# A hybrid decoder step on one core: U rows gathered one slot earlier, and cache pages laid over 32 partitions

## The chip, the core and the metric

The kernel runs on one core of one Trainium2 chip. The metric is the device time of one launch in microseconds: a median of 2755.46 over 3 runs (2750.58 to 2759.26). Everything is float32.

## What is computed

One layer for a prompt of 512 tokens (four tiles of 128) and a sample batch of 8 sequences x 4 tokens (one tile of 32 rows, called PT). Two parts of it matter here. The sample tokens attend to 4096 cached positions each, in 32 pages of 128 positions per sequence, by stick-breaking weights. And each token picks 16 of 16384 experts for each of 8 heads; an expert is a row of 1024 numbers in table U and one in table V.

```
def sb_attend(q, k, v, q_pos, k_pos, bias):
    z = jnp.einsum('bqhd,bkhd->bhqk', q.astype(F32), k.astype(F32)) * (q.shape[-1] ** -0.5)
    z = z + bias.astype(F32)[None, :, None, None]
    log_not = jnp.where(mask, jax.nn.log_sigmoid(-z), 0.0)
    suffix = lax.cumsum(log_not, axis=3, reverse=True) - log_not
    a = jnp.where(mask, jnp.exp(jax.nn.log_sigmoid(z) + suffix), 0.0)
    return jnp.einsum('bhqk,bkhd->bqhd', a, v.astype(F32))

def peer_block(h, w_q, sub_keys, u_tab, v_tab):
    ...
    e = ...   # 16 experts for each token and head, from two top-16 lists
    g = jax.nn.softmax(top, axis=-1)
    u = u_tab[e]
    act = jax.nn.gelu(jnp.einsum('thkd,td->thk', u, h).astype(F32))
    return jnp.einsum('thk,thkd->td', (g * act).astype(h.dtype), v_tab[e])
```

## The kernel before

There are two strands of work in one program. **The expert strand** is cut into 34 slots: slot i is one head of one prompt tile (8 slots per tile, 32 in all), and the last two slots are the sample tile's. A slot needs 128 x 16 rows of U and as many of V. They are fetched by GpSimd with indirect DMAs, 16 for U and 16 for V, each of 128 rows x 4 KB into one of 16 ring buffers (`ring[j]`). VectorE multiplies a U buffer with the token rows and sums it to one number per row (`dve_dots`, L2038); from the 16 numbers it makes the coefficients (`dve_weights`, L2049 to L2061, with an exponential on ScalarE, `act_gelu`, L2104, in its middle; L2056 is the first operation behind it). TensorE then multiplies each V buffer with its coefficients and adds into PSUM (`pe_weigh`, L2117, four buffers for each a of 0 to 3). `dve_topk` picks the experts of slot i+2 on VectorE; TensorE and ScalarE turn the index into place (`pe_turn_index`, L2084; `act_keep_index`, L2092).

GpSimd's program is the order of gathers: for slot i the 16 V gathers, the j-th after the j-th dot product of slot i has read its buffer (`u_used`); then the 16 U gathers of slot i+1, four at a time as a weighing of slot i has read its four V buffers (`v_used`). In the last slot of a tile it also loads the next tile's token rows (`load_h_rows`, L2125): 16 DMAs of 32 rows x 4 KB, each into 32 partitions.

**The mixer strand** is everything else: norms, projections, attention, retention, merging, in stages that are named by letters (N Q A R T G M O K) for the groups of tiles [0], [1, 2], [3, PT]; then stage D, the cached attention of the sample tile, and M O K for it; then the gates of the five tiles. Its weights are loaded by SyncE. Each engine runs the mixer strand between the pieces of the expert strand in an order that is fixed when the program is built: every piece of both strands has a due time in slots. `mixer.until(s)` emits all mixer pieces that are due by s, and `STAGE_TIMES` spreads the stages: groups 1 and 2 over slots -0.3 to 14.2, D over 14.25 to 26, M O K after it until 29.95, the gates over the rest (`GATE_SLOT`). In before, the weighing of slot i is due at i+0.1 to i+0.4, the dot products of slot i+1 at i+0.2 to i+0.84.

**Stage D** works in 64 units of four pages; four units are a period. SyncE reads a page number (L2178) and issues the page's DMA (L2183), 256 KB from `cache_k` or `cache_v`: partition p holds position p of the page, 2 KB, and the four pages of a unit lie side by side (`dst[:, k, :]`). TensorE transposes keys (`turn_keys`, L794), ScalarE copies them out of PSUM (`keep_keys`, L1258), TensorE computes the scores of 32 queries with four pages into four blocks of 32 partitions (L805). VectorE and ScalarE form the weights (Zd, Cd, Ad; 128 x 512 per period). TensorE transposes these in four pieces (`turn_weights`, L850), ScalarE copies them to `AdT` (`keep_weights`, L1296), and TensorE multiplies them with the value pages (`weigh_values`, L865).

## Time and profile before

| | |
|---|---|
| median of 3 runs | 2755.46 us |
| the profiled execution's own time | 2745.58 us, its span 2743.5 us |
| TensorE matmuls busy | 1814.7 us (66%) |
| VectorE busy | 1276.4 us (47%) |
| ScalarE busy | 497.6 us (18%) |
| GpSimd busy | 1296.6 us (47%) |
| DMA | 913.48 MB, mean 333 GB/s |
| gathers and token rows (queue 0) | 580.99 MB |
| SyncE's loads and stores (queue 1) | 324.59 MB |

Busy times are sums of the instructions' durations; DMA's busy share is a mean over the core's 16 DMA engines of the time that their packets took; where they are full it comes out at 1.02 to 1.03. The profile is one execution, the median is of other ones. "TensorE's clock" is what the chip granted, as a part of full speed: 0.80 over the whole span.

### The profile page before, as it was taken

What the parts mean: (1) busy time and instruction counts of PE and PEld (TensorE: products, weight loads), DVE (VectorE), ACT (ScalarE), POOL (GpSimd) and SP (SyncE); (2) the same over time, 40 slices, a digit from 0 to 9 for tenths busy, and PEclk for the clock granted to TensorE, in tenths of its full rate; (3) what the DMA queues carried; (4) which work ended last, traced back from release to release, by engine and by line L of the source; (5) the groups of instructions that cost most, each with busy time, mean ns of one, the idle gap of its engine ahead of it and who ended that gap; (6) DMA issues with size and microseconds to landing.
All of it is one profiled execution on the core that took longest, in us unless ns stands there. A gap on an engine that the chain in (4) does not pass through costs nothing.

```text
span 2743.5 us, 31504 instructions
## 1 busy us (share of the span) xinstructions
PE 1814.7 (66%) x10482; PEld 864.7 (32%) x10482; DVE 1276.4 (47%) x3210; ACT 497.6 (18%) x1061; POOL 1296.6 (47%) x1172
## 2 busy tenths in 40 slices
PE   6987687898965934787556666556665643364747
PEld 3443343343433412222233343333333310011212
DVE  1106664535354664644435354244342554664551
ACT  2112221101121100211122222222221200011121
POOL 0014634425545563645464542345235567876760
PEclk8998899999986965898878777767776766587878
DMA  6888958889968897999899999899899999999992
GB/s 210 279 263 308 388 182 337 312 302 368 396 241 293 314 359 270 367 355 398 340 347 380 383 342 343 322 397 355 316 350 356 361 402 386 384 405 405 346 375 79
DMA packets 338178, 913.48 MB, mean 333 GB/s; under 512 B 36865, under 2 KB 46242, under 8 KB 337378
## 3 DMA queue, kind: packets, MB, share of 16 engines
q0 software_dynamic: 160512, 580.99, 56.0%
q1 hardware_dynamic: 175250, 324.59, 33.2%
q10 hardware_dynamic: 2256, 5.90, 0.6%
q8 instruction: 85, 1.39, 0.2%
q14 instruction: 75, 0.61, 0.1%
HBM read 894.82 MB, written 16.52 MB: 332 GB/s over the span
## 4 chain that ended last, share of the span: by engine, by line
DMA 26%; PE 16%; POOL 8%; SPq 6%; issue 5%; DVE 4%; ACT 1%; DVEq 0%; ACTq 0%; POOLq 0%
DMA arena<-in_cache_v_dram 10%; POOL arena L2128 8%; DMA arena<-in_cache_k_dram 4%; SPq L2178 3%; PE ps L467 3%; SPq L2183 3%; PE ps L2117 3%; DMA arena<-in_peer_w_q_dram 3%; PE ps L794 2%; PE ps L1108 2%; DMA arena<-in_peer_u_dram,arena 2%; DMA arena<-in_peer_v_dram,arena 2%; PE ps L865 2%; DMA out_ret_sample_dram<-arena 2%; DMA arena<-in_w_in_dram 1%
## 5 line engine op out<-in xcount | busy, mean ns | idle before, releaser
L2128 POOL DMA_INDIRECT arena<-in_peer_u_dram,arena x544 | 615.3, 1131 | 994.2 <-PE ps L2117 804.8
L2038 DVE CUSTOM_DVE_ANT_0 arena<-arena 128x1024 f32<-128x1024 f32 x544 | 656.0, 1223 | 544.3 <-DMA arena<-in_peer_u_dram,arena 536.3
L467 PE MATMUL ps<-arena 128*128 128x512 f32 (+1 forms) x1472 | 686.9, 620 | 85.5 <-DMA arena<-in_peer_w_q_dram 30.9
L2128 POOL DMA_INDIRECT arena<-in_peer_v_dram,arena x544 | 640.6, 1178 | 202.9 <-issue 163.4
L467 PEld LDWEIGHTS ps<-arena 128*128 128x128 f32 (+1 forms) x1472 | 275.5, 193 | 471.0 <-issue 343.2
L2117 PE MATMUL ps<-arena 128*32 128x512 f32 x2176 | 322.3, 715 | 146.5 <-DMA arena<-in_peer_v_dram,arena 124.2
L794 PE MATMUL ps<-arena 128*128 128x128 f32 x1024 | 195.8, 353 | 209.5 <-DMA arena<-in_cache_k_dram 155.2
L794 PEld LDWEIGHTS ps<-arena 128*128 128x128 f32 x1024 | 154.8, 182 | 298.9 <-DMA arena<-in_cache_k_dram 158.5
L865 PE MATMUL ps<-arena 128*32 128x512 f32 x512 | 101.5, 876 | 152.6 <-DMA arena<-in_cache_v_dram 152.6
L1258 ACT ACTIVATE arena<-ps 128x512 f32<-128x512 f32 x256 | 143.4, 593 | 282.8 <-PE ps L794 282.5
L2117 PEld LDWEIGHTS ps<-arena 128*32 128x32 f32 x2176 | 71.5, 124 | 327.3 <-issue 300.9
L2125 POOL DMA_DIRECT2D arena<-h_for_experts x80 | 40.6, 523 | 188.4 <-DMA h_for_experts<-arena 188.4
L686 PE MATMUL ps<-arena 128*128 128x128 f32 (+1 forms) x360 | 57.6, 301 | 99.3 <-DVE arena L1920 34.5
L2056 DVE TENSOR_SCALAR arena<-arena 128x16 f32<-128x16 f32 x34 | 5.9, 175 | 219.1 <-ACT arena L2104 219.1
L805 PE MATMUL ps<-arena 128*32 128x128 f32 x2048 | 100.6, 360 | 1.3 <-ACT arena L1258 0.7
L686 PEld LDWEIGHTS ps<-arena 128*128 128x128 f32 (+1 forms) x360 | 46.1, 163 | 140.3 <-issue 66.9
L805 PEld LDWEIGHTS ps<-arena 128*32 128x32 f32 x2048 | 74.2, 145 | 20.8 <-issue 9.4
L1108 PE MATMUL ps<-arena 128*128 128x512 f32 (+1 forms) x160 | 72.1, 604 | 0.0
L865 PEld LDWEIGHTS ps<-arena 128*32 128x32 f32 x512 | 13.0, 129 | 173.8 <-DMA arena<-in_cache_v_dram 152.1
L2092 ACT ACTIVATE arena<-ps 128x16 int32<-128x16 f32 x34 | 6.3, 184 | 295.5 <-PE ps L2084 295.5
L477 PE MATMUL ps<-arena 128*32 128x512 f32 x288 | 50.6, 640 | 13.0 <-DMA arena<-in_w_a_up_dram 13.0
L1904 DVE TENSOR_TENSOR arena<-ps,arena 128x512 f32<-128x512 f32 (+1 forms) x20 | 13.7, 687 | 88.2 <-PE ps L467 88.2
(214 smaller groups left out, 1636.8 us busy)
## 6 DMA issues: line engine op xcount, KB each, us to landing
arena<-in_w_in_dram SPq DMA_DIRECT2D x156, 512.0 KB, 7.5
arena<-in_cache_k_dram SPq DMA_DIRECT2D x256, 256.0 KB
arena<-in_cache_v_dram SPq DMA_DIRECT2D x256, 256.0 KB
arena<-in_peer_w_q_dram SPq DMA_DIRECT2D x64, 512.0 KB, 12.6
arena<-in_w_out_dram SPq DMA_DIRECT2D x32, 512.0 KB, 10.1
arena<-in_w_b_up_dram SPq DMA_DIRECT2D x24, 512.0 KB, 6.6
arena<-h_for_experts POOLq DMA_DIRECT2D x80, 128.0 KB, 13.4
arena<-in_peer_u_dram,arena POOLq DMA_INDIRECT x544, 9.4
```

Source lines behind the costliest of these rows:

```text
L467: last = pe.matmul(bank[0:rows(t), :], x[:, c, cs], weight(pe, g.no, name, c), start=(c == 0), stop=(c == nd - 1))
L686: last = pe.transpose(bank[:, k * P:k * P + n], src[0:n, k * P:(k + 1) * P], ident[0:n, 0:n])
L794: last = pe.transpose(ps[:, hp % 2, k * P:(k + 1) * P], KP[i % 2][:, k, hp * P:(hp + 1) * P], ident)
L805: last = pe.matmul(ps[32 * k:32 * k + 32, 2, r * P:(r + 1) * P], Qb[:, p // 2 % 2, hp, :], KPT[:, r % 2, hp, k * P:(k + 1) * P], start=(hp ...
L865: last = pe.matmul(ps[32 * k:32 * k + 32, 3, :], AdT[:, r, 32 * k:32 * k + 32], VP[i % 2][:, k, :], start=(m == 0 and r == 0 and k > 0), s ...
L1108: last = pe.matmul(bank[0:n, :], XT[:, c, 0:n], WG[k][:, c, :], start=(c == 0), stop=(c == DC - 1))
L1258: act.activation(KPT[:, i % 2, hp, :], ps[:, hp % 2, :], ACT.Copy).then_inc(keys_kept, 1)
L2038: dve.tensor_tensor_reduce(ring[j], ring[j], HREP[:, g, :], 1.0, 0.0, ALU.mult, ALU.add, A16[:, p, 4 * g + a:4 * g + a + 1]).then_inc(u_us ...
L2117: last = pe.matmul(ps[32 * g:32 * g + 32, V_SUM + n, :], DG[:, p, 4 * g + a, :], ring[4 * a + g][:, n * 512:(n + 1) * 512], start=(first_o ...
L2128: pool.indirect_dma_start(ring[j], None, table, bass.IndirectOffsetOnAxis(ap=IDX[:, i % 2, 4 * g + a:4 * g + a + 1], axis=0)).then_inc(row ...
L2178: return sp.value_load(table[0:1, at:at + 1], min_val=0, max_val=ins["cache_k"].shape[1] - 1)
L2183: sp.dma_start(dst[:, k, :], pages[bass.ds(page(u // 4, u % 4, k), 1)].rearrange("a p d -> p (a d)")).then_inc(landed, 16)
```

## The change

Three things change together.

- **Order of the expert strand.** U rows of slots 0 and 1 are gathered first; then, for each slot i, the V rows of slot i, the j-th after the j-th dot product of slot i+1, and the U rows of slot i+2 after the weighings of slot i. The ring still has 16 buffers. The index has three buffers in place of two. The weighing of slot i is due at i+0.5 to i+0.95, behind the turning of the index of i+2. The sum of a tile is added one slot later, and the last gate's due times move to 33.97 to 34.2. The last slot's V rows wait for the weighings of the slot before it.
- **Cache pages.** Page k of a unit goes to partitions 32k to 32k+31: partition 32k+m holds positions 4m to 4m+3, one run of 8 KB. ScalarE's key copy writes the columns back into page order, every fourth element at a time.
- **Turning of the weights.** TensorE's four transposes and ScalarE's copy per period go. ScalarE's exponential writes `Ad` in another column order, and VectorE turns each 32x32 block in one instruction. Semaphores that followed from the removed steps are replaced.

```
...
 GATE_ORDER = [0, 1, 2, 3, PT]
-GATE_SLOT = {0: (30.1, 31.0), 1: (31.0, 32.0), 2: (32.0, 32.9), 3: (32.9, 33.5), PT: (33.7, 33.9)}
+GATE_SLOT = {0: (30.1, 31.0), 1: (31.0, 32.0), 2: (32.0, 32.9), 3: (32.9, 33.5), PT: (33.97, 34.2)}
 PARTS_OF_TIME = [([(0, s) for s in "NQARTGMOK"], -2.0, -1.0), ([(1, "N")], -0.98, -0.92), ([(1, s) for s in "QARTGMOK"], -0.3, 5.95),
...
         EG = small(2, 2, TOPK)
-        IDX = small(2, TOPK).bitcast(I32)
+        IDX = small(3, TOPK).bitcast(I32)
         GP, G16, A16 = small(2, TOPK), small(2, TOPK), small(2, TOPK)
...
                 if b:
-                    pe.wait_ge(w_kept, 2 * b - 1)
+                    pe.wait_ge(zn_put, b)
                 pe.wait_ge(q_block, 2 * b + 2)
...
                 if b:
-                    pe.wait_ge(w_kept, 2 * b)
+                    pe.wait_ge(an_kept, b)
                 pe.transpose(ps[0:NS, 4, P:P + NS], An[0:NS, :], ident[0:NS, 0:NS]).then_inc(an_turned, 1)
...
                 if p:
-                    pe.wait_ge(w_kept, p)
+                    pe.wait_ge(carry_put, p)
                 if p + 1 < PERIODS:
...
-            def turn_weights(p):
-                b, m = p // 2, p % 2
-                pe.wait_ge(w_put, p + 1)
-                if m:
-                    if b + 1 < DECB:
-                        pe.wait_ge(zn_put, b + 2)
-                else:
-                    pe.wait_ge(an_kept, b + 1)
-                for r in range(4):
-                    last = pe.transpose(ps[:, 4, r * P:(r + 1) * P], Ad[:, r * P:(r + 1) * P], ident)
-                last.then_inc(w_turned, 1)
...
                 pe.wait_ge(o_copied, b + 1)
-                pe.wait_ge(w_kept, min(2 * b + 3, PERIODS))
+                if b:
+                    pe.wait_ge(o_kept, 2 * b)
                 for hp in range(HP):
...
                     weigh_values(p - 2, r)
-                if r == 3 and 1 <= p <= PERIODS:
-                    turn_weights(p - 1)
                 if u + 1 < 4 * PERIODS:
...
                     act.wait_ge(keys_turned, HP * i + hp + 1)
-                    act.activation(KPT[:, i % 2, hp, :], ps[:, hp % 2, :], ACT.Copy).then_inc(keys_kept, 1)
+                    dst = KPT[:, i % 2, hp, :].rearrange("p (n e) -> p e n", e=4)
+                    act.activation(dst, ps[:, hp % 2, :].rearrange("p (e n) -> p e n", e=4), ACT.Copy).then_inc(keys_kept, 1)
...
                 if p:
-                    act.wait_ge(w_turned, p)
+                    act.wait_ge(w_kept, p)
                 want_exp(act)
-                act.activation(Ad, Cd, ACT.Exp).then_inc(w_put, 1)
-            def keep_weights(p):
-                act.wait_ge(w_turned, p + 1)
-                if p:
-                    act.wait_ge(values_used, 4 * p)
-                act.activation(AdT.rearrange("p r n -> p (r n)"), ps[:, 4, :], ACT.Copy).then_inc(w_kept, 1)
+                dst = Ad.rearrange("p (r e m) -> p r m e", r=4, e=4)
+                act.activation(dst, Cd.rearrange("p (r m e) -> p r m e", r=4, e=4), ACT.Exp).then_inc(w_put, 1)
...
                     keep_new_weights(p // 2)
-                if r == 3 and 1 <= p <= PERIODS:
-                    keep_weights(p - 1)
                 if u + 1 < 4 * PERIODS:
...
+            def turn_weights(p):
+                dve.wait_ge(w_put, p + 1)
+                if p:
+                    dve.wait_ge(values_used, 4 * p)
+                dve.transpose(AdT.rearrange("p r n -> p (r n)"), Ad).then_inc(w_kept, 1)
...
                         new_sums(p // 2)
+                if r == 3 and 1 <= p <= PERIODS:
+                    yield when(g.no, "D", u + 1.45)
+                    turn_weights(p - 1)
                 if r == 3 and p < PERIODS:
...
+        def u_landed(i):
+            return 16 * max(2 * i, 1)
+        def v_landed(i):
+            return 16 * min(2 * i + 3, 2 * SLOTS)
...
                     dve.wait_ge(hrep_in[g], 64 * (blk + 1))
-                dve.wait_ge(row_in[j], i * 32 + 16)
+                dve.wait_ge(row_in[j], u_landed(i))
                 dve.tensor_tensor_reduce(ring[j], ring[j], HREP[:, g, :], 1.0, 0.0, ALU.mult, ALU.add,
...
             for g in range(4):
-                pe.wait_ge(row_in[4 * a + g], i * 32 + 32)
+                pe.wait_ge(row_in[4 * a + g], v_landed(i))
             for n in range(2):
...
         def gather(pool, table, i, j, g, a):
-            pool.indirect_dma_start(ring[j], None, table, bass.IndirectOffsetOnAxis(ap=IDX[:, i % 2, 4 * g + a:4 * g + a + 1], axis=0)
+            pool.indirect_dma_start(ring[j], None, table, bass.IndirectOffsetOnAxis(ap=IDX[:, i % 3, 4 * g + a:4 * g + a + 1], axis=0)
                                     ).then_inc(row_in[j], 16)
...
                     for k in range(4):
-                        sp.dma_start(dst[:, k, :], pages[bass.ds(page(u // 4, u % 4, k), 1)].rearrange("a p d -> p (a d)")).then_inc(landed, 16)
+                        rows_ = pages[bass.ds(page(u // 4, u % 4, k), 1)].rearrange("a (m e) d -> (a m) (e d)", e=4)
+                        sp.dma_start(dst[32 * k:32 * k + 32].rearrange("p e d -> p (e d)"), rows_).then_inc(landed, 16)
...
                     gather(pool, u_rows, 0, j, g, a)
+                pool.wait_ge(idx_put, 4)
+                for j, (g, a) in enumerate(U_ORDER):
+                    pool.wait_ge(u_used, j + 1)
+                    gather(pool, u_rows, 1, j, g, a)
                 for i in range(SLOTS):
-                    ends = last_of(i) and i + 1 < SLOTS
+                    ends = last_of(i + 1) if i + 2 < SLOTS else False
                     if ends:
-                        t = BLOCKS[BLOCK_OF[i] + 1][0]
+                        t = BLOCKS[BLOCK_OF[i + 1] + 1][0]
                         pool.wait_ge(h2_stored, 16 * GROUPS[LATE_IN[t]].ln)
                     for j, (g, a) in enumerate(V_ORDER):
-                        pool.wait_ge(u_used, i * 16 + j + 1)
+                        if i + 1 < SLOTS:
+                            pool.wait_ge(u_used, (i + 1) * 16 + j + 1)
+                        elif j % 4 == 0:
+                            pool.wait_ge(v_used, 4 * (i - 1) + j // 4 + 1)
                         gather(pool, v_rows, i, j, g, a)
...
                             load_h_rows(pool, t, j // 4)
-                    if i + 1 < SLOTS:
-                        pool.wait_ge(idx_put, 2 * (i + 1) + 2)
+                    if i + 2 < SLOTS:
+                        pool.wait_ge(idx_put, 2 * (i + 2) + 2)
                         for j, (g, a) in enumerate(U_ORDER):
...
                                 pool.wait_ge(v_used, 4 * i + j // 4 + 1)
-                            gather(pool, u_rows, i + 1, j, g, a)
+                            gather(pool, u_rows, i + 2, j, g, a)
...
                 for i in range(SLOTS):
+                    if i + 2 < SLOTS:
+                        mixer.until(i + 0.45)
+                        pe_turn_index(pe, i + 2)
                     for a in range(4):
-                        mixer.until(i + 0.1 + 0.1 * a)
+                        mixer.until(i + 0.5 + 0.15 * a)
                         pe_weigh(pe, i, a)
-                    if i + 2 < SLOTS:
-                        mixer.until(i + 0.5)
-                        pe_turn_index(pe, i + 2)
-                mixer.until(SLOTS)
+                mixer.until(SLOTS + 1)
...
                         mixer.until(i + 0.2 + 0.04 * j)
-                        if j == 10 and last_of(i):
-                            dve_add(dve, i)
+                        if j == 1 and i and last_of(i - 1):
+                            dve_add(dve, i - 1)
                     mixer.until(i)
...
                         dve_dots(dve, i + 1, between)
-                    else:
-                        dve_add(dve, i)
-                mixer.until(SLOTS)
+                mixer.until(SLOTS - 0.05)
+                dve_add(dve, SLOTS - 1)
+                mixer.until(SLOTS + 1)
...
                         act_softmax(act, i + 2)
+                        mixer.until(i + 0.45)
+                        act_keep_index(act, i + 2)
+                    if i and last_of(i - 1) and BLOCK_OF[i - 1] < PT - 1:
+                        e = BLOCKS[BLOCK_OF[i - 1]][0]
                         mixer.until(i + 0.5)
-                        act_keep_index(act, i + 2)
-                    if last_of(i) and t < PT - 1:
-                        mixer.until(i + 0.65)
-                        act.wait_ge(x_added, 2 * BLOCK_OF[i] + 2)
-                        act.dma_start(xd[t * P:(t + 1) * P, :], XB).then_inc(xb_stored, 16)
+                        act.wait_ge(x_added, 2 * BLOCK_OF[i - 1] + 2)
+                        act.dma_start(xd[e * P:(e + 1) * P, :], XB).then_inc(xb_stored, 16)
                     if t and t != PT and i == BLOCKS[BLOCK_OF[i]][1][0] + 2:
```

The rows below are the engines' instruction lists as built, with line, operation, result and operand, shape and count. First GpSimd's start, before: L2128 is a gather of 128 rows, L2125 a load of token rows.

```order
L2125 DMA arena<-h_for_experts 32x1024 x16
L2128 DMA arena<-in_peer_u_dram,arena 128x1024 x16
L2128 DMA arena<-in_peer_v_dram,arena 128x1024 x16
L2128 DMA arena<-in_peer_u_dram,arena 128x1024 x16
L2128 DMA arena<-in_peer_v_dram,arena 128x1024 x16
```

The same place now (the gather is at L2127):

```order
L2124 DMA arena<-h_for_experts 32x1024 x16
L2127 DMA arena<-in_peer_u_dram,arena 128x1024 x32
L2127 DMA arena<-in_peer_v_dram,arena 128x1024 x16
L2127 DMA arena<-in_peer_u_dram,arena 128x1024 x16
L2127 DMA arena<-in_peer_v_dram,arena 128x1024 x16
```

A second set of 16 U gathers stands ahead of the first V gathers, and every later U set is one slot further on.

Second, TensorE in the attention stage of group 1, before: L2117 is the weighing, L2084 the index, L744, L756, L758 and L770 are the attention's scores, suffix sums and outputs.

```order
L2117 MATMUL ps<-arena 32x512 x24
L354 MATMUL ps<-arena 1x1
L2084 MATMUL ps<-arena 32x8 x16
L744 MATMUL ps<-arena 128x128 x16
L756 MATMUL ps<-arena 128x512 x2
L758 MATMUL ps<-arena 128x512
L744 MATMUL ps<-arena 128x128 x6
L770 MATMUL ps<-arena 64x128 x8
L756 MATMUL ps<-arena 128x512 x2
L758 MATMUL ps<-arena 128x512
L744 MATMUL ps<-arena 128x128 x6
L770 MATMUL ps<-arena 64x128 x8
```

The same place now (weighing L2116, index L2083):

```order
L2083 MATMUL ps<-arena 32x8 x16
L2116 MATMUL ps<-arena 32x512 x8
L744 MATMUL ps<-arena 128x128 x16
L2116 MATMUL ps<-arena 32x512 x8
L756 MATMUL ps<-arena 128x512 x2
L758 MATMUL ps<-arena 128x512
L744 MATMUL ps<-arena 128x128 x6
L2116 MATMUL ps<-arena 32x512 x8
L770 MATMUL ps<-arena 64x128 x8
```

Three weighings stood in one row and no other until the stage's end; now they are spread through the stage, behind the index.

Third, TensorE in stage D where a period's weights were turned, before: L794 turns keys, L805 is scores, L836 and L839 the carry, L865 the values, L850 the turning of weights.

```order
L836 MATMUL ps<-arena 128x1
L839 MATMUL ps<-arena 128x1
L865 MATMUL ps<-arena 32x512 x4
L794 MATMUL ps<-arena 128x128 x16
L805 MATMUL ps<-arena 32x128 x16
L865 MATMUL ps<-arena 32x512 x4
L850 MATMUL ps<-arena 128x128 x4
L794 MATMUL ps<-arena 128x128 x16
```

The same place now (values L853):

```order
L836 MATMUL ps<-arena 128x1
L839 MATMUL ps<-arena 128x1
L853 MATMUL ps<-arena 32x512 x4
L2116 MATMUL ps<-arena 32x512 x8
L794 MATMUL ps<-arena 128x128 x16
L805 MATMUL ps<-arena 32x128 x16
L853 MATMUL ps<-arena 32x512 x4
L2116 MATMUL ps<-arena 32x512 x8
```

The four transposes are gone, the carry stays, and a weighing stands where it was due later in the slot.

## Rows read from the trace of the kernel before

**Rows 1.** The page, part 2: DMA's busy tenths in 40 equal slices of the span.
```profile
DMA  6888958889968897999899999899899999999992
```

**Rows 2.** Busy time by stage: us, engines busy (instructions), granted clock, DMA share, GB/s.
```profile
0.00:215.00 215.00, 176.75 (x474) 84.15 (x475) 28.46 (x64) 38.28 (x76) 8.15 (x20) 0.93 0.77 257
215.00:1350.00 1135.00, 849.48 (x3838) 386.90 (x3840) 596.57 (x1510) 191.97 (x399) 557.33 (x496) 0.86 0.87 325
1350.00:2205.00 855.00, 511.81 (x4786) 304.08 (x4782) 375.32 (x973) 206.43 (x435) 387.11 (x352) 0.73 0.97 353
2205.00:2745.00 540.00, 276.68 (x1402) 89.53 (x1394) 276.06 (x667) 60.87 (x151) 344.02 (x304) 0.74 0.91 346
```

**Rows 3.** GpSimd's waits in 215 to 1350: line, what it waited for, us, times, longest.
```profile
POOL arena L2128 <- PE ps L2117: 375.5, 31, 37.6
```

**Rows 4.** The three slices of 50 us with the least DMA, columns as in rows 2.
```profile
350.00:400.00 50.00, 38.86 (x196) 20.27 (x197) 30.34 (x82) 9.26 (x18) 14.29 (x13) 0.90 0.34 114
750.00:800.00 50.00, 36.38 (x175) 16.74 (x174) 23.64 (x68) 13.51 (x26) 9.14 (x10) 0.83 0.52 188
1050.00:1100.00 50.00, 25.47 (x163) 11.52 (x163) 27.32 (x81) 0.61 (x3) 13.96 (x12) 0.64 0.64 221
```

**Rows 5.** VectorE's and TensorE's waits in 215 to 1350.
```profile
DVE arena L2038 <- DMA arena<-in_peer_u_dram,arena: 196.7, 92, 27.4
DVE arena L2056 <- ACT arena L2104: 131.5, 15, 30.9
PE ps L2117 <- DMA arena<-in_peer_v_dram,arena: 34.6, 5, 10.9
```

**Rows 6.** VectorE's longest wait in 1350 to 2205.
```profile
DVE arena L2038 <- DMA arena<-in_peer_u_dram,arena: 161.3, 87, 15.6
```

**Rows 7.** The chain of work that ended last, 1350 to 2205, by line.
```profile
by line: DMA arena<-in_cache_v_dram 32.4%; DMA arena<-in_cache_k_dram 11.6%; SPq L2178 10.3%; SPq L2183 8.7%; PE ps L794 7.8%; issue 7.4%; PE ps L865 5.4%; PE ps L2117 3.8%; PE ps L805 2.4%; DMA arena<-in_peer_u_dram,arena 2.1%; ACT arena L
```

**Rows 8.** Loads with 128 partitions beside gathers, columns as in rows 2.
```profile
1450.00:1455.00 5.00, 2.63 (x47) 2.03 (x44) 4.82 (x10) 1.61 (x3) 4.08 (x4) 1.00 1.03 402
```

**Rows 9.** GpSimd in order of time: the 32-partition loads of h rows (start, us, line, count).
```profile
2556.64 2.04 POOL L2125 DMA_DIRECT2D arena<-h_for_experts  x4
...
2579.06 2.04 POOL L2125 DMA_DIRECT2D arena<-h_for_experts  x4
```

**Rows 10.** Before, during and after these loads, columns as in rows 2.
```profile
2200.00:2564.00 364.00, 160.54 (x974) 48.25 (x974) 213.97 (x533) 27.60 (x81) 260.60 (x220) 0.71 1.02 396
2564.00:2594.00 30.00, 21.26 (x78) 7.62 (x78) 9.74 (x40) 6.74 (x16) 24.21 (x32) 0.71 1.03 292
2594.00:2640.00 46.00, 26.86 (x126) 10.38 (x127) 24.70 (x48) 8.20 (x19) 33.37 (x30) 0.78 1.03 399
```

**Rows 11.** DMA in 2260 to 2300: GB/s per us; 32-partition loads (KB, us to landing).
```profile
GB/s 410 410 401 406 422 397 426 397 422 381 360 176 240 252 397 408 393 404 401 406 399 399 401 399 406 412 387 408 295 238 266 254 340 397 406 404 406 399 397 412
arena<-sample_merge SPq DMA_DIRECT2D x2, 128.0 KB, 6.4
arena<-in_x_sample_dram SPq DMA_DIRECT2D x1, 128.0 KB, 22.7
```

**Rows 12.** Groups of instructions in 1350 to 2205: count, busy us, mean ns, idle before.
```profile
L1258 ACT ACTIVATE arena<-ps 128x512 f32<-128x512 f32 x256 | 143.4, 593 | 282.8 <-PE ps L794 282.5
L1296 ACT ACTIVATE arena<-ps 128x512 f32<-128x512 f32 x15 | 9.0, 598 | 57.9 <-PE ps L850 57.9
L1716 DVE TENSOR_TENSOR_SCAN arena<-arena 128x512 f32<-128x512 f32 x16 | 19.6, 1224 | 0.5
L850 PE MATMUL ps<-arena 128*128 128x128 f32 x60 | 13.5, 366 | 0.0
```

**Rows 13.** SyncE issues cache pages: start, us, line, count; all key pages, KB each.
```profile
1358.52 8.11 SPq L2183 DMA_DIRECT2D arena<-in_cache_k_dram  x8
arena<-in_cache_k_dram SPq DMA_DIRECT2D x256, 256.0 KB
```

**Rows 14.** The last V rows' matmuls on the chain.
```profile
2697.05 5.33 PE ps L2117 x48
```

More of the change, by code:

```diff
@@ L589, in bass_decoder_step @@
             sem("d_" + n) for n in ("logits", "ln", "total", "carry", "carry_kept", "argument"))
-        w_put, w_turned, w_kept, values_used, o_copied, o_turned, o_kept = (
-            sem("d_" + n) for n in ("weights", "weights_turned", "weights_kept", "values_used", "o_copied", "o_turned", "o_kept"))
+        w_put, w_kept, values_used, o_copied, o_turned, o_kept = (
+            sem("d_" + n) for n in ("weights", "weights_turned", "values_used", "o_copied", "o_turned", "o_kept"))
         r_rot = sem("r_rotated")
@@ L2091, in act_keep_index @@
             src = ps[:, 5, 0:32].rearrange("p (g c a) -> p g c a", g=4, c=2)
-            act.activation(IDX[:, p, :].rearrange("p (g a) -> p g a", g=4), src[:, :, 0, :], ACT.Copy).then_inc(idx_put, 1)
+            act.activation(IDX[:, i % 3, :].rearrange("p (g a) -> p g a", g=4), src[:, :, 0, :], ACT.Copy).then_inc(idx_put, 1)
             act.activation(GP[:, p, :].rearrange("p (g a) -> p g a", g=4), src[:, :, 1, :], ACT.Copy).then_inc(idx_put, 1)
@@ L2438, in _ @@
                         load_xb(t)
-                mixer.until(SLOTS)
+                mixer.until(SLOTS + 1)
 _INS = ["x_prompt", "x_sample", "cache_k", "cache_v", "state_ret", "page_table", "p_prompt", "p_sample",
```

## The prediction

> **What bounds the kernel now.** I read the page's DMA row first [rows 1]: 8 and 9 in nearly every slice, so the question in each stage is whether the DMA engines are full. The table by stage answers it [rows 2]; a full stretch shows a share of 1.02 to 1.03 and 396 to 402 GB/s [rows 8, 10].
>
> - 215 to 1350 us (mixer groups 1 and 2 beside slots 0 to 14): share 0.87, TensorE busy 849 of 1135 us. Neither is full. GpSimd waited 375.5 us in 31 waits for TensorE's weighing matmuls (L2117), 37.6 us in the longest [rows 3], and the DMA engines drained: 0.34, 0.52 and 0.64 in the worst slices [rows 4]. In this stretch the order of the work is the bound.
> - 1350 to 2205 us (the cache stage D): share 0.97. The chain is 44% loads of cache pages, and 19% SyncE's own work on them [rows 7]. This stage is bound by DMA: 353 GB/s x 855 us = 302 MB.
> - 2205 us to the end: share 0.91 over all, 1.02 until 2564 [rows 2, 10]. Bound by DMA up to the last gates.
>
> The sum is made against the profiled execution's own 2745.6 us (span 2743.5 and 2.1 around it). That is 10 us under the median of the runs, 2755.5; I add these 10 us at the end.
>
> **Part 1, the order of gathers.** No byte is added. Before, the weighing of slot i stands at i+0.1 to i+0.4 of TensorE's order and needs slot i's coefficients, which VectorE finishes only after the last dot product and an exponential on ScalarE. VectorE waited 131.5 us in 15 waits for that exponential (L2056), 196.7 us for U rows, and TensorE 34.6 us for V rows [rows 5]. After, the coefficients are half a slot old when the weighing starts, U rows are in flight before the previous V rows, and the four weighings are spread over i+0.5 to i+0.95, so the stretch of TensorE's order without one falls from 0.7 to 0.55 slot. What does not change: sixteen buffers, and each still goes U, dot, V, weigh, U.
> What it can give: with the DMA engines full, 215 to 1350 would take 0.87/1.03 x 1135 = 959 us, a gain of 176, and that is the far end. The other end is 0 or a little below, as V rows of slot i now wait for dot products of slot i+1, and TensorE waits for those rows with mixer work queued behind it: at worst it gets the 197 us of waits that VectorE had, of which TensorE, 75% busy, passes on perhaps a third, +65. The three worst slices lack 0.69, 0.51 and 0.39 of 50 us, 80 us in all [rows 4]. They come from long pieces of mixer work in TensorE's order ahead of a weighing, and spreading removes such a gap only in part: I take half, and a little for the smaller gaps: -45. In D and after, DMA is full and the new order has nothing to fill: 0.
> At the end there is a new wait: V(33) has its buffers only after the weighing of slot 32, where before it followed its own dot products. The last weighings ran at 2697 [rows 14] with the gate's 40 us behind them. Sixteen more gathers wait for one landing: 0 to +15, I take +5, since the gate of tile 3 lies beside it.
>
> **Part 2, cache pages over 32 partitions.** 512 pages of 256 KB [rows 13] are 134.2 MB. Before, a page is 128 rows of 2 KB over all partitions; beside gathers that runs at 402 GB/s at a share of 1.03 [rows 8]. After, it is 32 rows of 8 KB into partitions 32k to 32k+31. The trace has such loads, in small number, and they are dear:
>
> - GpSimd's h rows, 32 partitions x 4 KB, four blocks in turn as the pages will be. Sixteen were issued from 2556.6 to 2581 [rows 9]. In 2564 to 2594 the engines were as busy as ever (1.03) but moved 292 GB/s, with 396 before and 399 behind [rows 10]. 30 us x 292 = 8.76 MB; without the 2.10 MB of h rows 6.66 MB, 16.8 us at 396. So 13.2 us went to 2.10 MB: 159 GB/s, 2.5 times the usual price.
> - SyncE's own: two loads of 128 KB (L2298, L2299) near 2267. The row per microsecond falls from 405 to 360, 176, 240, 252 [rows 11]: 592 KB not moved for 262 KB loaded, 3.3 times the price. Near 2288 a second pair (x_sample and a gain row over 32 partitions) does the same: 295, 238, 266, 254, 340. The seven low values average 246 GB/s for everything in flight, gathers too.
>
> So a 32-partition load slows the engines that work for others as well. How much of D it covers sets the price. (a) If pages are always under way, all 302 MB move at 246: 1228 us, +373. (b) If an engine alternates one 8 KB page row with one 4 KB gather row, pages are two thirds of 246, 164 GB/s; some 130 MB of them fall into D and take 793 us, carry 65 MB of gathers, and the other 107 MB take 270 at 396: 1063 us, +208. Ends: 0 if engines spread themselves so over different blocks that they never meet, and +505 if pages cost what h rows did (134.2 MB at 159 is 844 us, at 396 it is 339). I take +255, nearer to (b), because slots throttle gathers and pages together but queued pages let some engines be at blocks 0 and 1 while others are at 2 and 3.
>
> The row shows that the reach of a load matters, and one rule speaks to it. The Trainium skill (SBUF — State Buffer, "Door 1: The DMA port swizzle") says that 32 adjacent partitions reach 8 of 16 ports, 218 instead of 436 GB/s, and that two loads on different halves gain only 6% over one. By that rule the pages take 616 instead of 308 us, +308, and the total would be 3023 for the runs; it leaves little to engines that spread. The trace agrees in sign, and its small loads cost more than the rule's factor of two.
>
> **Part 3, the cheap edits in D.** TensorE loses 16 x 4 transposes (60 took 13.5 us), ScalarE 16 copies (15 took 9.0) [rows 12]; both engines wait for DMA there: 0. VectorE gets 16 turnings of 128x512; its 128x512 operations take up to 1.22 us [rows 12], 20 us at most, and it waited 161 us for U rows [rows 6]: 0. If part 2 costs nothing this cover stays. ScalarE's wait before the removed copy (57.9 us, for values weighed and weights turned) moves to VectorE, with logits and dot products queued behind it, and V gathers wait for those: 0 to +58, I take 0, for pages are later still. ScalarE's 256 key copies (593 ns) now write every fourth element; if that doubled them it is +152 us of an engine busy 206 of 855: hidden in a longer D, up to +50 in a short one. SyncE's issue costs 1.01 us a page (8.11 for 8) [rows 13] and may fall to half with fewer rows: 0 to -40 (L2183 is 8.7% of D's chain), I take 0, since pages queue at the engines anyway.
>
> Sum: 2745.6 - 45 + 5 + 255 = 2960.6; with the 10 us for the runs, **2970 us**.
>
> **The rivals.**
> 1. The pages are free and the order gains; the result is faster. Mechanism: SyncE issues a page in 1.01 us and a landing takes some ten, so eight or more pages are queued, two blocks in each half, and engines drift apart until each port is served evenly. It decides from the point where D keeps its 353 GB/s. For it: queued pages are many, the small loads measured were few. Against: h rows were queued just so, four blocks in turn, and still cost 2.5 times. Time: 2745.6 - 45 + 5 + 10 = 2716; with a gain of 130 instead of 45 it is 2630.
> 2. Pages cost all that h rows did: +505 instead of +255: 3220. For: the lone pairs were even dearer. Against: 8 KB rows alternate with gathers on another queue, which halves their weight in time.
> 3. The order loses: TensorE waits for V rows in place of VectorE for U rows (+65), and spreading makes the pages cheap (+0 to +100): 2755 + 65 + 50 = 2870 without the gain of part 1, and down to 2755 where the two parts cancel.
>
> **How the numbers follow.** Forecast (2850 to 3110): 0.48. Rival 2 (3110 and above): 0.16. Rival 1 (2610 to 2747): 0.22. Rival 3: 0.14, of which 0.05 within 0.3% of before (about what a measurement of this kernel can tell from no change) and 0.09 slower. Faster 0.22, same 0.05, slower 0.73. The likeliest case alone is 2850 to 3110. For 8 in 10 I leave out the stronger half of rival 2 above 3190 and the stronger gains of rival 1 below 2690.
>
> **What would show it.** Right: in D the DMA share stays near 1.0 while GB/s falls from 353 to about 270, D takes about 1100 us, packets of pages take long, and the slot time there grows from 73 to 94 us; before D, GpSimd's 375 us of waits fall and the worst slices rise. The page step is wrong if D keeps 350 GB/s or more; the order step is wrong if 215 to 1350 does not shorten, and its reason is wrong if VectorE's waits for U rows stay. If both D's rate and 215 to 1350 are as before, rival 3's cancelling is out too, and the change did nothing.

## The result and the profile after

The changed kernel took 3054.1 us (3039.5 to 3062.0, 4 runs) against 2753.0 (2748.6 to 2759.3, 4 runs): ratio 1.109, 95% interval 1.105 to 1.113. The profiled execution's own time is 3052.9 us, its span 3050.8. The forecast was 2970, the likeliest case alone 2850 to 3110.

The busy time by stage of the kernel after, cut where its stage D begins and ends (columns as in [rows 2]):

```profile
215.00:1360.00 1145.00, 853.87 (x3829) 388.77 (x3827) 594.09 (x1533) 193.65 (x403) 572.85 (x496) 0.86 0.87 322
1360.00:2549.00 1189.00, 545.14 (x4848) 297.08 (x4848) 398.63 (x1001) 315.28 (x419) 389.31 (x378) 0.65 1.01 267
2550.00:3051.00 501.00, 261.37 (x1270) 86.56 (x1270) 252.45 (x629) 59.19 (x146) 313.04 (x278) 0.75 0.90 342
```

The same cut of the kernel before, for D (from the load of the page table to the last product with values):

```profile
1355.00:2243.00 888.00, 525.91 (x4892) 307.74 (x4896) 388.11 (x976) 206.94 (x435) 411.61 (x370) 0.73 0.97 357
```

D takes 1189 us where it took 888: +301. Outside D there are 6 us in all: D begins 5 us later, and 502 us lie behind its end at 2549 where 501 did. In D the DMA engines are busier than before (1.01 against 0.97) and move less: 267 against 357 GB/s. TensorE's own work hardly changed (545 against 526 us) though its granted clock fell from 0.73 to 0.65. That is what a slower transfer looks like in this table: a full share and fewer bytes.

The DMA view of 1700 to 1740 us of the kernel after, one value per microsecond:

```profile
GB/s 250 225 266 213 262 213 254 225 229 258 209 238 238 238 225 258 229 217 213 266 291 401 410 418 410 406 410 414 410 401 414 418 401 410 410 418 406 406 373 246
```

Here everything together moves at some 236 GB/s while pages are under way, close to what the lone loads of [rows 11] did (their seven low values averaged 246); then the rate jumps within two microseconds to 409, which I read as the page queue running empty and only gathers being left. The means of the two stretches (1700 to 1720, 1721 to 1738) are 236 and 409, and if D knows only these two rates, one can estimate how long pages were under way: 1189 us x 267 = 317 MB; 409 GB/s for x us and 236 for the rest gives x = 213, so 976 us, four fifths of D. The same view over all of D bears this out: of the 1200 values from 1360 to 2560, 974 are below 320 GB/s and average 237, the other 226 average 400. 134.2 MB of pages in 976 us are 138 GB/s.

The longest pieces of the chain in 1640 to 1760, and the waits of TensorE and VectorE in D (1360 to 2550), kernel after:

```profile
1661.53 14.38 DMA arena<-in_cache_v_dram
...
1682.76 46.75 DMA arena<-in_peer_v_dram,arena
```

```profile
PE ps L2116 <- DMA arena<-in_peer_v_dram,arena: 348.2, 26, 31.5
DVE arena L1702 <- PE ps L839: 188.7, 15, 37.5
DVE arena L1712 <- PE ps L853: 164.0, 14, 36.8
```

A gather of V rows, itself over all partitions, took 46.75 us to land behind pages. TensorE waits 348 us for such rows, and VectorE behind TensorE. These rows are the victim. The page loads slow them, yet on D's chain the V rows stand with 31% and the value pages with 17%: the longest name on a chain need not be the cause.

The groups that answer to [rows 12]: the key copy and the exponential that write every fourth or a permuted element, and VectorE's turning.

```profile
L1246 ACT ACTIVATE arena<-ps 128x512 f32<-128x512 f32 x256 | 257.4, 1118 | 541.3 <-PE ps L794 541.3
L1279 ACT ACTIVATE arena<-arena 128x512 f32<-128x512 f32 x16 | 17.7, 1105 | 32.5 <-DVE arena L1704 32.5
L1712 DVE STREAM_TRANSPOSE arena<-arena 128x512 f32<-128x512 f32 x16 | 11.4, 710 | 164.0 <-PE ps L853 164.0
```

### The profile page after: what moved, and what is told of

It is laid out like the page before. It is cut to its first block, busy times and chain, and to the rows that moved or that the text cites. A ratio compares the mean times of both kernels' runs of the same rounds, so it can differ in the third digit from the quotient of the medians.

```text
span 3050.8 us, 31360 instructions
## 1 busy us (share of the span) xinstructions
PE 1836.7 (60%) x10418; PEld 855.5 (28%) x10418; DVE 1273.6 (42%) x3226; ACT 607.0 (20%) x1045; POOL 1284.3 (42%) x1172
## 4 chain that ended last, share of the span: by engine, by line
DMA 31%; PE 15%; POOL 8%; issue 6%; DVE 5%; SPq 4%; another core or an unknown queue 3%; ACT 2%; DVEq 0%; ACTq 0%; POOLq 0%
DMA arena<-in_peer_v_dram,arena 16%; POOL arena L2127 8%; DMA arena<-in_cache_v_dram 6%; PE ps L2116 4%; PE ps L467 3%; SPq L2177 2%; PE ps L1095 2%; SPq L2183 2%; DMA arena<-in_w_ple_gate_dram 1%; DVE arena L2037 1%; DMA arena<-in_peer_u_dram,arena 1%; PE ps L794 1%; DMA arena<-in_cache_k_dram 1%; PE ps L853 1%
## 5 line engine op out<-in xcount | busy, mean ns | idle before, releaser
L2127 POOL DMA_INDIRECT arena<-in_peer_v_dram,arena x544 | 697.4, 1282 | 1096.6 <-DVE arena L2037 956.4
L2116 PE MATMUL ps<-arena 128*32 128x512 f32 x2176 | 372.0, 811 | 623.9 <-DMA arena<-in_peer_v_dram,arena 623.9
L2037 DVE CUSTOM_DVE_ANT_0 arena<-arena 128x1024 f32<-128x1024 f32 x544 | 641.8, 1220 | 223.1 <-DMA arena<-in_peer_u_dram,arena 213.1
L2127 POOL DMA_INDIRECT arena<-in_peer_u_dram,arena x544 | 546.1, 1004 | 433.1 <-PE ps L2116 238.0
L1246 ACT ACTIVATE arena<-ps 128x512 f32<-128x512 f32 x256 | 257.4, 1118 | 541.3 <-PE ps L794 541.3
L2116 PEld LDWEIGHTS ps<-arena 128*32 128x32 f32 x2176 | 78.3, 133 | 832.1 <-issue 806.7
L794 PE MATMUL ps<-arena 128*128 128x128 f32 x1024 | 198.6, 352 | 179.7 <-DMA arena<-in_cache_k_dram 151.6
L794 PEld LDWEIGHTS ps<-arena 128*128 128x128 f32 x1024 | 153.3, 181 | 294.7 <-DMA arena<-in_cache_k_dram 147.5
L853 PE MATMUL ps<-arena 128*32 128x512 f32 x512 | 97.0, 840 | 119.5 <-DMA arena<-in_cache_v_dram 119.4
L805 PE MATMUL ps<-arena 128*32 128x128 f32 x2048 | 94.3, 342 | 2.0 <-ACT arena L1246 2.0
L1712 DVE STREAM_TRANSPOSE arena<-arena 128x512 f32<-128x512 f32 x16 | 11.4, 710 | 164.0 <-PE ps L853 164.0
L805 PEld LDWEIGHTS ps<-arena 128*32 128x32 f32 x2048 | 69.2, 137 | 20.2 <-issue 14.7
```

Source lines behind the costliest of these rows:

```text
L794: last = pe.transpose(ps[:, hp % 2, k * P:(k + 1) * P], KP[i % 2][:, k, hp * P:(hp + 1) * P], ident)
L805: last = pe.matmul(ps[32 * k:32 * k + 32, 2, r * P:(r + 1) * P], Qb[:, p // 2 % 2, hp, :], KPT[:, r % 2, hp, k * P:(k + 1) * P], start=(hp ...
L853: last = pe.matmul(ps[32 * k:32 * k + 32, 3, :], AdT[:, r, 32 * k:32 * k + 32], VP[i % 2][:, k, :], start=(m == 0 and r == 0 and k > 0), s ...
L1246: act.activation(dst, ps[:, hp % 2, :].rearrange("p (e n) -> p e n", e=4), ACT.Copy).then_inc(keys_kept, 1)
L2037: dve.tensor_tensor_reduce(ring[j], ring[j], HREP[:, g, :], 1.0, 0.0, ALU.mult, ALU.add, A16[:, p, 4 * g + a:4 * g + a + 1]).then_inc(u_us ...
L2116: last = pe.matmul(ps[32 * g:32 * g + 32, V_SUM + n, :], DG[:, p, 4 * g + a, :], ring[4 * a + g][:, n * 512:(n + 1) * 512], start=(first_o ...
```

## The experiments

All ratios are to the kernel before, run in turn with the other on the same chip, where it took 2747 to 2750 us; they can differ by 0.2% from the quotient of the medians.

### The order alone

Edit: the kernel before with all of the change but the pages, the key copy and the turning of weights.

> The kernel before with only the new order of gathers and weighings; cache pages over 128 partitions, weights turned by TensorE. The full change took 3054 us against 2753, and its trace is 5 us longer before stage D, 301 us in D and 2 behind it. Theory A (the pages are the price, the order is worth nothing here): 2745 to 2770 us, with TensorE's waits for V rows (121 us in 215 to 1360 of the full change, 35 before) there too. Rival B (the price in D comes from both together: V rows stuck behind slow pages hold TensorE, 348 us of waits in D): here D also lengthens by 30 us or more, since V rows are waited for, 2785 to 2850. Rival C (the order gains what I forecast, and something else in the change hid it): 2700 to 2720.

Measured: 2740.4 us, ratio 0.9964 (0.9943 to 0.9984). D from 1360 to 2240:

```profile
1360.00:2240.00 880.00, 524.00 (x4908) 294.73 (x4912) 385.21 (x988) 205.69 (x437) 418.51 (x380) 0.73 0.98 362
```

There is no price in D without the pages, which rules out B. The time is 5 us below the range of theory A and far above that of C: the order gives 0.4%, about 10 us, not the 45 that I forecast. And it doesn't give them where I forecast them: D begins at 1360, 5 us later than before, and is then 8 us shorter. Below are the stretch before D, and three of its slices of 50 us, columns as in [rows 2]:

```profile
215.00:1350.00 1135.00, 850.00 (x3790) 386.72 (x3789) 587.39 (x1498) 188.96 (x394) 565.77 (x492) 0.86 0.87 324
300.00:350.00 50.00, 33.79 (x233) 19.79 (x232) 29.33 (x62) 18.63 (x25) 21.97 (x22) 0.83 0.68 247
850.00:900.00 50.00, 42.31 (x264) 28.06 (x264) 25.40 (x46) 13.66 (x19) 19.52 (x18) 0.89 0.63 221
1100.00:1150.00 50.00, 18.33 (x114) 6.49 (x112) 31.33 (x85) 9.03 (x15) 22.04 (x12) 0.67 0.64 240
```

The three slices of [rows 4] went from a DMA share of 0.34, 0.52 and 0.64 to 0.73, 0.75 and 0.91: about half of what they lacked was filled, as I had counted. But the three slices shown here, now the lowest, had 0.97, 0.80 and 0.97 before. The share of the whole stretch is 0.87 as before. The waits in 215 to 1350, beside those of [rows 5], show what took the place of VectorE's:

```profile
PE ps L2125 <- DMA arena<-in_peer_v_dram,arena: 119.5, 17, 21.5
...
DVE arena L2064 <- ACT arena L2112: 157.4, 14, 53.2
...
POOL arena L2136 <- DVE arena L2046: 327.9, 59, 15.0
...
POOL arena L2136 <- PE ps L2125: 91.7, 16, 16.1
```

Of VectorE's 196.7 us for U rows 10.8 are left, as intended. In their place TensorE waits 119.5 us for V rows (34.6 before), with mixer work behind it; VectorE waits longer for the exponential (157.4, before 131.5); and GpSimd, which had waited 375.5 us for TensorE [rows 3] and 27.4 for VectorE, waits 91.7 and 327.9: no less in all.

### The pages alone

Edit: the kernel before with only the pages over 32 partitions, the key copy and the turning on VectorE.

> The kernel before with only the cache pages over 32 partitions and the weights turned on VectorE; the order of gathers as before. Theory A: D takes about 1190 us at 265 to 270 GB/s, 3040 to 3070 us in all. Rival B (interaction with the order): 2850 to 2980 us, D at 290 GB/s or more. Rival C: 3080 to 3100, if the order had hidden some of the price.

Measured: 3052.1 us, ratio 1.109 (1.106 to 1.113): the whole loss.

```profile
1358.00:2552.00 1194.00, 555.50 (x4832) 308.53 (x4832) 392.68 (x990) 316.05 (x419) 387.36 (x375) 0.65 1.01 265
```

With the old order the waits have other names. Over the whole span VectorE waited 927.2 us for U rows where 536.3 us were idle before:

```profile
DVE arena L2029 <- DMA arena<-in_peer_u_dram,arena: 927.2, 202, 54.4
```

TensorE's 348 us for V rows in the kernel after and VectorE's here I read as the same loss (the ratio is 1.109 both times), seen at whichever engine stands at the gathers.

### The changed kernel with each page over 128 partitions

```
-                        sp.dma_start(dst[32 * k:32 * k + 32].rearrange("p e d -> p (e d)"), rows_).then_inc(landed, 16)
+                        sp.dma_start(dst[:, k, :], pages[bass.ds(page(u // 4, u % 4, k), 1)].rearrange("a p d -> p (a d)")).then_inc(landed, 16)
```

> The changed kernel with the one DMA statement of before: each cache page over 128 partitions in rows of 2 KB. Turning on VectorE, ScalarE's key copy with every fourth element (1118 ns in place of 593) and the new order stay. Positions then lie in other places than the later steps assume, so the sample tile's attention isn't the reference's; the amount of work is the same. Theory A (the reach of a load over partitions is the whole price): 2755 to 2790 us, D near 890 us at 355 GB/s. Rival D (the slower key copy, or VectorE's new wait for weighed values, 164 us in the trace, is a good part of it): 2850 us or more.

Measured: 2742.3 us, ratio 0.9975 (0.9960 to 0.9989). That is below the range of theory A, and 2 us from the order alone. One DMA statement takes away all of the loss:

```profile
1366.00:2241.00 875.00, 517.99 (x4844) 289.98 (x4848) 393.36 (x1002) 317.39 (x419) 422.52 (x380) 0.73 0.99 364
```

ScalarE is as busy as in the kernel after (317 us), so the key copy at 1118 ns costs nothing here, and neither does VectorE's wait for weighed values (L1712, 101.8 us in 1350 to 2250 of this kernel).

### Halves in turn

```
-                    for k in range(4):
+                    for k in (0, 2, 1, 3):
```

> The changed kernel with the four pages of a unit issued in the order 0, 2, 1, 3, so that neighbours in the queue go to different halves of the partitions. If the 16 DMA engines drift by a page or more against each other, neighbours in different halves share the load: 2950 to 3020 us, D at 280 GB/s or more. If they stay together within a page (the Trainium skill, SBUF — State Buffer, section on two DMAs for both halves, gives 6% for such a pair), or drift by far more than a page: within 20 us of 3054.

Measured: 3030.7 us, ratio 1.101 (1.097 to 1.105), D 1164 us at 272 GB/s. 23 us better than the change, 8% of the loss: between the two expectations and near to the second. That one had two readings, engines that stay together within a page and engines that drift by far more, and this run doesn't tell them apart.

### Pages over 64 partitions

```
+                        rows_ = pages[...].rearrange("a (m e) d -> (a m) (e d)", e=2)
+                        at = dst[64 * (k % 2):64 * (k % 2) + 64, 2 * (k // 2):2 * (k // 2) + 2]
+                        sp.dma_start(at.rearrange("p e d -> p (e d)"), rows_).then_inc(landed, 16)
```

> The changed kernel with each page over 64 partitions in rows of 4 KB, two pages on partitions 0 to 63 and two on 64 to 127, issued in turn. Positions lie in other places than the later steps assume, so the sample tile's attention isn't the reference's. Over 32 partitions the same kernel took 3054 us, with halves in turn 3031, over 128 partitions 2742. Theory P (what counts is how many of the 16 ports a load reaches; the Trainium skill, SBUF — State Buffer, Door 1, gives 64 adjacent partitions the same 8 ports as 32): 3000 to 3040 us. Rival E (what counts is how many partitions, or how many rows each of the 16 DMA engines has in a load: 2 at 32, 4 at 64, 8 at 128): in the middle, 2850 to 2930 us.

Measured: 3015.6 us, ratio 1.099 (1.095 to 1.102).

```profile
1362.00:2513.00 1151.00, 558.00 (x4844) 302.55 (x4848) 395.19 (x1004) 316.20 (x421) 410.57 (x380) 0.66 1.01 276
```

64 partitions, halves in turn, cost nearly what 32 with halves in turn do (3016 and 3031), and 128 cost nothing. A rival by the number of partitions or of rows per engine wanted 2850 to 2930 and is out. The Trainium skill (SBUF — State Buffer, "Door 1: The DMA port swizzle") says just this, that 0 to 63 reach the same 8 ports as 0 to 31; the runs agree (3016 and 3031 us, against 2742 over all partitions). The ports themselves show in no trace.

### One DMA of 1 MB for four pages, in rows of 8 KB and of 2 KB

```
-                    for k in range(4):
...
+                    four = pages[4 * u:4 * u + 4].rearrange("a (m e) d -> (a m) (e d)", e=4)
+                    sp.dma_start(dst.rearrange("p e d -> p (e d)"), four).then_inc(landed, 16)
```

> The changed kernel with the same layout in the arena, the same rows of 8 KB and the same bytes, but one DMA of 1 MB over all 128 partitions in place of four of 256 KB over 32. To make that one DMA, the page table is left out: a unit takes four neighbouring pages of the cache, so the sample tile's attention isn't the reference's. Theory P (reach): D near 890 us at 355 GB/s, 2720 to 2745 us, SyncE's issue gone with it. Rival R (rows of 8 KB, not the reach, are what slows the gathers beside them, because each turn of the page queue takes twice as long as a gather row): 2950 us or more.

Measured: 2670.4 us, ratio 0.971 (0.969 to 0.974).

```profile
1373.00:2179.00 806.00, 466.67 (x4846) 258.62 (x4848) 395.21 (x1003) 315.75 (x420) 418.25 (x377) 0.78 1.00 394
```

As many bytes, from other pages of the cache, go into the same places in the same 8 KB rows: 394 GB/s over D. Rows of 8 KB are not what is slow. And it is 72 us better than pages over 128 partitions one by one, which I had not expected. In rows of 2 KB:

> One DMA of 1 MB per unit over all 128 partitions as in four_in_one (2670 us), but in rows of 2 KB, four to a partition, from four neighbouring pages; page table left out, and positions lie in other places than the later steps assume, so the sample tile's attention isn't the reference's. Pages over 128 partitions, one DMA each in rows of 2 KB, took 2742 us. It tells what the other 72 us were: rows of 8 KB next to gathers (then about 2742 here), or fewer DMAs and SyncE's issue time of 1 us for each of 512 (then about 2670).

Measured: 2708.5 us, ratio 0.984 (0.982 to 0.987), between the two answers.

```profile
1369.00:2209.00 840.00, 501.11 (x4848) 280.79 (x4852) 393.81 (x1001) 317.35 (x419) 420.92 (x380) 0.75 1.01 379
```

By the ratios (0.9975, 0.984, 0.971) half of the 72 us, some 36, is the one DMA in place of four, with three quarters of SyncE's issues and all its reads of page numbers gone, and half the longer rows. That the pages are neighbours in memory is part of both kernels; how much of the first half it is was not tried.

### The token rows over 128 partitions, in the kernel before

The prediction priced GpSimd's h rows, which the kernel before loads into 32 partitions at a time. If that price is right there is something to gain before any change.

```
-            for b in range(4):
-                pool.dma_start(HREP[32 * b:32 * b + 32, g, :], src).then_inc(hrep_in[g], 16)
+            pool.indirect_dma_start(HREP[:, g, :], None, h2d[t], bass.IndirectOffsetOnAxis(ap=at, axis=0)).then_inc(hrep_in[g], 16)
```

(`at` holds 32g + p mod 32 for partition p, a constant; `h2d` is one tensor per tile.)

> The kernel before with the token rows (h rows) brought to all 128 partitions by one indirect DMA of 128 rows, where four DMAs of 32 rows into 32 partitions each did it. Same bytes. My prediction priced these rows at 159 GB/s against 396: four blocks of them fall into stretches with full DMA, 8.4 MB, 53 us against 21. Theory P: 2746 minus 20 to 32 us, ratio 0.988 to 0.993. Rival: the DMA engines had slack behind these loads, or the four reads of the same rows are what is slow there: within 0.3% of before.

Measured: 2705.3 us, ratio 0.985 (0.981 to 0.988), 44 us by the medians and 42 by the ratio, more than the 20 to 32 expected. The last tile's token rows were gathered from 2531 to 2553; the place that moved 292 GB/s in [rows 10] now shows:

```profile
2530.00:2560.00 30.00, 18.46 (x66) 6.91 (x70) 16.18 (x55) 6.95 (x18) 23.29 (x23) 0.72 1.02 404
```

Each row is still read four times, so neither the four reads nor the copying was slow. What changed is the reach, and four DMAs have become one. At the price of the section above (some 36 us for 384 DMAs fewer) the 60 fewer here would be 6 us, an estimate; the rest I put down to the reach, but no run here changes it alone for the token rows.

### Both, and later due times for the weighings

> The new order of gathers with pages as before (2740 us alone, ratio 0.9964), and the token rows by one indirect DMA over 128 partitions. If both effects add: ratio 0.984 to 0.990, 2705 to 2720 us. If the new order's slack already hides the token rows: 0.994 to 0.997.

Measured: 2715.6 us, ratio 0.988 (0.985 to 0.991). That lies in the range that I had set for "adding", but the token rows had turned out to be worth more than that range counted on: adding to their 0.985 wanted 0.981. It is no better than the token rows alone, so the order's 10 us don't add.

```
-                        mixer.until(i + 0.5 + 0.15 * a)
+                        mixer.until(i + 0.6 + 0.115 * a)
```

> The kernel with both, and TensorE's weighings due at i+0.6 to i+0.945 in place of i+0.5 to i+0.95. In the new order TensorE waited 312 us in all for V rows with mixer work behind the wait. If these waits set the pace where DMA isn't full: 5 to 25 us faster than order_h. If another engine's wait takes their place (VectorE behind the exponential, 157 us): within 8 us of it.

Measured: 2677.4 us, ratio 0.974 (0.971 to 0.978), the best kernel with the reference's outputs: some 70 us under the kernel before, and 38 under the one with both, more than the 5 to 25 expected.

> The new order alone (2740 us), with the weighings due at i+0.6 to i+0.945; token rows by four loads as before. With the token rows gathered over 128 partitions the later due times were worth 38 us (2716 to 2677). If that is the due times' own: 2700 to 2712 us here, ratio 0.982 to 0.987. If it needs the cheaper token rows: 2730 to 2745.

Measured (new order with later due times, token rows as before): 2706.7 us, ratio 0.984 (0.982 to 0.986). As expected if the gain is the due times' own: on the new order they are worth 34 us without the token rows. In 215 to 1350 of this kernel:

```profile
PE ps L2125 <- DMA arena<-in_peer_v_dram,arena: 80.5, 14, 10.3
```

```profile
215.00:1350.00 1135.00, 860.84 (x3842) 395.70 (x3841) 607.92 (x1561) 194.50 (x405) 578.45 (x504) 0.86 0.89 328
```

TensorE's wait for V rows falls from 119.5 to 80.5 us, and D begins 25 us earlier (its page table is loaded at 1335.7, against 1360.2). Whether later due times would help the old order as well was not tried, so these 34 us are shown for the new order alone.

## Why the prediction was right, and where it was off

- **Part 2, the pages (+255): the mechanism was right, the size short by 46.** It measured +301 between the traces, and +307 between the changed kernel and the same one with wide pages (ratios 1.109 and 0.9975, of 2750 us). The step that was mis-sized is (b): with one page row to one gather row, I let pages be two thirds of 246 GB/s, 164. By the estimate above they got 138, since the total was 236 and pages were 58% of it, and they were under way for 976 us, not 793. I also took a value nearer to (b) for engines that would spread over both halves; issuing halves in turn, which helps it, gained 23 us, and how much they spread without that help no run shows. (a), +373, was too high, since pages were not always under way. That I cut D at 2205, 38 us early and with 302 MB for 317, matters little: (b) redone with the whole of D gives +213 for +208.
- **Rival 1** (pages free) is out: D kept 267 GB/s, not 353. **Rival 2** (3220) was too far, by 204 us in D, and the traces divide them. Worked out as it was for h rows, with D's other 183 MB at 396 GB/s (463 us), pages took 726 of the 1189 us: 185 GB/s, not 159, so 2.1 times the usual price and not 2.5 (+387, not +505). And D had room before: its 317 MB at 396 GB/s are 801 us of the 888, so 87 us of the price went into that room. 387 - 87 = 300, which is what was measured. (The 138 GB/s above is what pages got while gathers moved beside them, another measure, and not to be set beside 159.)
- **Part 1, the order (-45): failed.** Spreading did remove the three worst gaps in part, by about the half that I had taken. The failing step is that I counted this as gained time: other slices lost as much, the DMA share of the stretch stayed 0.87, and D began 5 us later, with the change and with the order alone, which is worth -10 us over the whole kernel. VectorE's waits for U rows did go, but the price that I had put only at the far end came with it: TensorE waits for V rows. Moving the first weighing of a slot by a tenth of it, the next two by less and the last hardly at all, is what bought a gain (-34); I had read the due times as given.
- **Rival 3's** first half, that TensorE's wait replaces VectorE's, was what happened, though for a small gain and not for +65; its second half, cheap pages, not.
- **The end (+5):** 502 us behind D against 501: +1.
- **Part 3, the cheap edits:** 0 together. The kernel with all of them and wide pages runs at 2742, the order alone at 2740. The key copy did nearly double, as the bound had it (593 to 1118 ns), and was hidden. SyncE's issue did not fall with a quarter of the rows: 7.99 us for 8 pages, 8.11 before [rows 13].

```profile
1362.22 7.99 SPq L2183 DMA_DIRECT2D arena<-in_cache_k_dram  x8
```

Between the traces the change cost 307 us, and the forecast had 215. The 92 us between them are 46 of the pages and 50 of the order, less 4 of the end: the errors didn't cancel, and the time lies in the range of 2850 to 3110 because that range left room for them. The right sign and most of the size come from one step, that the few narrow loads of the kernel before price the pages.

Not settled: how the loss divides between ports that are shared and engines that wait for each other. No run takes the engines apart one by one.

## What to carry to other kernels

Read the DMA share and the GB/s together: here a full share with fewer bytes marked loads that reach few partitions, and the small ones that a kernel already has give the price before a large one is moved. Where DMA is full, lay loads over all 128 partitions, even if it takes an indirect DMA; the same bytes over 32 or 64 slowed the gathers beside them. When a wait is moved by a new order, try the due times of the work around it anew: here they were worth 34 us, the order 10.

## What the runs showed that I had not expected

- Merging four loads of 256 KB over 128 partitions into one of 1 MB gained some 36 us, and rows of 8 KB in place of 2 KB as much again, in a stage whose DMA share was already 0.99 (D went from 364 to 379 to 394 GB/s).
- ScalarE's operations of 128x512 that write every fourth element or a permuted order took 1118 and 1105 ns, against 593 and 630 for those that write in a row.
- Token rows by one indirect DMA over 128 partitions in place of four plain ones over 32 gained 44 us, for 10.5 MB of 913.
